# Two layers of an S5/Fourier backbone on one core: folded token transforms and a rebuilt beginning

## What was changed

- The token DFT uses the symmetry cos(2 pi k t/n) = cos(2 pi k (n-t)/n), sin the negative. ACT writes the projected head twice over, the first half ahead and the second half reversed, into a wider XF (`fold_out`, two activations for latent only, four with context, in place of one). `channels` adds both halves in PSUM with CW and a copy CWr whose imaginary part has the other sign, so it makes half as many token blocks from twice as many products each. `tokens` then has 4 products of 512 columns (and 2 of 256 for context). The middle token, the one without a partner, goes through `middle_tokens` and is added as a per-partition constant of alternating sign: `round_fourier` and `fourier_rest` take even and odd tokens separately (step 2).
- DFT tables: half loaded. Fourier work uses other PSUM banks; channels(0) no longer waits for all projections. `fourier_rest(0)` on DVE comes after quarter 2, ahead of quarter 3.
- FFN: yT isn't cleared; the first down group is copied.
- Beginning: the parameters are issued by SP and ACT, the context and x by POOL first of all; rides 0 to 3 follow without a wait. SP requests tiles 0 and 1 after x has landed, tile 2 after ride 3. Rides 4 to 7 are requested after tile 1 and xT; on TensorE they stand among the first two FFN tiles. DVE also copies the context part. Coefficients of chunks 0 to 3 are made after four rides, of 4 to 6 after five, of 7 after six. Of the S5 powers the second part comes after `pre_vector`; a new semaphore s_pow says that it is done, and ACT (before the first gate) and POOL wait for it. Rides 8 and 9 are requested earlier, before ACT's last two chunks of h.

```diff
+        def both_ways(n, dst, ahead, behind):
+            nc.tensor.matmul(dst, XF[:, n, ahead:ahead + 128], CW[:, n]..., start=True, stop=False)
+            return nc.tensor.matmul(dst, XF[:, n, behind:behind + 128], CWr[:, n]..., start=False, stop=True)
         def channels(n):
+            pe.wait_ge(proj_read, M.n0["proj_read"] + HC + n + 1)
+            for j in range(2):
+                ins = both_ways(n, ps[:, bank, 256 * j:256 * j + 256], LAT0 + 128 * j, LATR + 128 * j)
+            if not tok0:
+                ins = both_ways(n, ps[:, bank + 1, 0:256], 0, CTXR)
...
-                todo = [(b, a) for b in blocks for a in range(2)]
+            for k, (j, a) in enumerate(((0, 0), (0, 1), (1, 0), (1, 1))):
+                ins = nc.tensor.matmul(ps[:, bl, 0:SEQ], PQ[:, n, j, a, :], seqCS[:, a, j, :], ...)
+            if not tok0:
+                for a in range(2):
+                    ins = nc.tensor.matmul(ps[:, bc, 0:CTX], PQ[:, n, 2, a, :], ctxCS[:, a, :], ...)
...
         def fourier_rest(n):
+                for odd in range(2):
+                    at = slice(t0 + odd, t1, 2)
+                    ins = nc.vector.scalar_tensor_tensor(hL[:, HC + n, at], token_ps(M, n, v)[:, odd::2],
+                                                         pm[:, v, odd, n:n + 1], hH[:, HC + n, at]..., ALU.add,
+                                                         ALU.subtract)
...
             turn_back(q)
-        for n in range(HC - 1):
+            if q == 2:
+                fourier_rest(0)
+        for n in range(1, HC - 1):
             fourier_rest(n)
...
         gate_up(0, 0)
+        if F.ride0 == FIRST_RIDES:
+            sp.wait_ge(ada_first[START_RIDES - 1], 16)
         gate_up(1, 2)
...
+        def late_rides(place):
+            if place == 0:
+                late_ride(4)
+            elif place == 1:
+                ada_turn(pe, 4, 4, 128)
+                late_ride(5)
+            elif place == 2:
+                ada_turn(pe, 5, 5, 128)
+            elif place == 5:
+                pe.wait_ge(h_lo, KC)
+                ada_ride(pe, 6, 6, 0)
+                ada_ride(pe, 7, 7, 0)
+            elif place == 6:
+                ada_turn(pe, 6, 6, 128)
+        if F.ride0 == FIRST_RIDES:
+            first_groups(pe, F.base, 2, pre, late_rides)
+            pe.wait_ge(ada_taken, 6)
+            gate_up(2, 2, None)
+            ada_turn(pe, 7, 7, 128)
...
-        for m in range(KC):
-            nc.vector.memset(yT[:, m, F.tok0:TOK], 0.0).then_inc(down_read, 1)
...
     def start_pool(pool):
+        pool.dma_start(xin[:, 0:2, :], ctx_in...).then_inc(s_xctx, 16)
+        pool.dma_start(xin[:, 2:6, :], x...).then_inc(s_xin, 16)
...
         for R in range(FIRST_RIDES):
-            if R == 2:
-                pool.wait_ge(s_xin, 32)
-            if R >= 6:
-                pool.wait_ge(ada_used, R - 5)
+            if R == START_RIDES:
+                pool.wait_ge(raw_ready[1], 16)
+                pool.wait_ge(s_xlat, KC)
...
-        for R in range(FIRST_RIDES):        # TensorE: all eight rides and turns, before the FFN
...
-        pe.wait_ge(ada_taken, FIRST_RIDES)
+        ada_ride(pe, 0, 0, 0)
+        pre_tensor(pe, pres[0])
+        ada_ride(pe, 1, 1, 0)
+        ada_turn(pe, 0, 4, 0)
+        pre_spread(pe, pres[0])
+        ada_ride(pe, 2, 2, 0)
+        ada_turn(pe, 1, 5, 0)
+        ada_ride(pe, 3, 3, 0)
+        ada_turn(pe, 2, 4, 128)
+        ada_turn(pe, 3, 5, 128)
...
+        for n in range(2):                  # DVE, after the powers
+            split_lo(dve, n)
+        dve.wait_ge(ada_taken, START_RIDES)
+        coef_pre(dve, pres[0], 0, 4)
+        pre_vector(dve, pres[0])
+        split_lo(dve, 2)
+        make_fold(dve, FIRST_RIDES)
```

More of the change, by code:

```diff
@@ L221, in plink @@
         pool.wait_ge(pool_chain, counts["pool"])
-    ada_first = [sem(f"ada_first{i}") for i in range(6)]
+    ada_first = [sem(f"ada_first{i}") for i in range(8)]
     ada_ready = [sem("ada_ready0"), sem("ada_ready1")]
@@ L495, in first_groups @@
                 ins.then_inc(w_used, 1)
+            if between and (u == count - 1 if k < lead else k == KC - 1):
+                between(k if k < lead else lead + u)
     def ffn_sync(sp, F):
@@ L787, in next_ride @@
                 ada_dma(act, R)
-        if F.ride0 is not None:
+        if F.ride0 is not None and F.ride0 != FIRST_RIDES:
             act.wait_ge(h_lo, KC * F.pre.nth + KC)
@@ L810, in up @@
             split_hi(act, F.base + i + 3)
+        begins = F.ride0 == FIRST_RIDES
+        if begins:
+            take_rows(act, 6, 6, 0)
+            act.wait_ge(s_pow, 1)
         for j in range(2):
             gate(2 * j, 2 * j, j, None)
+            if begins:
+                take_turned(act, 6 + j, 6 + j, 128)
+            if begins and j == 0:
+                take_rows(act, 7, 7, 0)
             up(2 * j + 1, j)
@@ L1425, in pre_vector @@
         for m in range(first, KC):
+            if N.after is None and m in LATE_COEFS:
+                dve.wait_ge(ada_taken, LATE_COEFS[m][0])
+                coef_pre(dve, N, m, LATE_COEFS[m][1])
+                dsync(dve)
             if m >= 2:
@@ L1795, in proj @@
             else:
[L1796 to L1797 removed]
+                fold_out(m - HC, 2 * (m % 2)).then_inc(proj_read, 1)
             if m + 3 < 8:
@@ L2154, in start_scalar @@
         nc.scalar.activation(skipD[:].rearrange("p g l q -> p (g l q)"), ps[:, 6, 400:416], ACT.Copy).then_inc(s_parT, 1)
-        for v in range(2):
-            nc.scalar.activation(siluC[:, :, v], ps[:, 6, 384 + 8 * v:392 + 8 * v], ACT.Silu).then_inc(s_silu, 1)
         act.wait_ge(s_lam, 1)
@@ L2159, in start_scalar @@
         nc.scalar.activation(r8[:], lamT[:, 1, 0:64], ACT.Exp, scale=float(T8)).then_inc(s_trig, 1)
+        for v in range(2):
+            nc.scalar.activation(siluC[:, :, v], ps[:, 6, 384 + 8 * v:392 + 8 * v], ACT.Silu).then_inc(s_silu, 1)
         act.wait_ge(s_red, 1)
@@ L2260, in start_vector @@
         dlink(dve, tt(P8R[:], lt[:, 13, :], t0, ALU.mult))
-        dlink(dve, tt(P8I[:], lt[:, 14, :], t0, ALU.mult))
-        dsync(dve)
-        for n in range(SPLIT_SLOTS):
-            split_lo(dve, n)
-        dve.wait_ge(s_parT, 3)
-        dve.wait_ge(ada_taken, 2 * KC // RIDE + 1)
-        coef_pre(dve, pres[0])
-        pre_vector(dve, pres[0])
+        tt(P8I[:], lt[:, 14, :], t0, ALU.mult).then_inc(s_pow, 1)
     def end_tensor(pe, N):
```

319 lines of the change are left out of this document (186 added, 133 removed).

## The computation

```
for l in 0, 1:
  mod = silu(c) @ w_ada[l] + b_ada[l]            # one vector for latent, one for context; 9 chunks of 1024
  x = x + 0.5 * gate * rms(swiglu(shift + (1+scale) * rms(x)))         # first FFN, D_FF = 2816
  h = (shift + (1+scale) * rms(x)) @ w_in
  y = [ S5 scan both ways over h[:, :512], gelu, GLU | FNet over h[:, 512:] ] @ w_out
  x = x + gate * rms(y)
  x = x + 0.5 * gate * rms(swiglu(...))           # second FFN
FNet: real part of a 2-D DFT over (tokens, 128 channels of a head), then a 128x128 matrix per head
```

## Baseline

| what | us |
|---|---|
| median of three runs (lowest, highest) | 2696.45 (2695.09, 2696.85) |
| the profiled execution, its own time | 2699.14 |
| its span on the core | 2697.3 |
| TensorE busy in the span | 2620.2 (97%) |
| DVE, ACT, POOL busy | 1641.0, 718.1, 827.6 |
| mean granted TensorE clock | 0.996 |
| first FFN product, from the span's start | 58.97 |

### Profiler output for the unedited kernel

One profiled execution on the slowest core, in us unless ns is written; L12 is line 12 of the kernel. 1 busy time (PEld: TensorE's weight loads), 2 busy tenths in 40 slices (PEclk: granted clock), 3 DMA queues, 4 the chain that ended last, 5 costly groups with the idle time before them and its releaser, 6 DMA issues.

```text
span 2697.3 us, 40977 instructions
## 1 busy us (share of the span) xinstructions
PE 2620.2 (97%) x17108; PEld 2446.3 (91%) x17108; DVE 1641.0 (61%) x2293; ACT 718.1 (27%) x1022; POOL 827.6 (31%) x1292
## 2 busy tenths in 40 slices
PE   6999999999999999999999999999999999999998
PEld 4999999998969899999999899999999868788886
DVE  5688878867563677667666733443434684644444
ACT  5212212123314422112112412122113414322222
POOL 1268876832140200000000248677651051000001
PEclk9999999999999999999999999999999999999999
DMA  9534443453464143443442322222223556233331
GB/s 333 141 118 160 142 155 130 164 178 128 127 182 143 40 133 119 132 125 117 132 127 85 92 83 84 92 87 92 92 94 128 174 166 188 71 94 101 95 94 63
DMA packets 340466, 337.19 MB, mean 125 GB/s; under 512 B 52529, under 2 KB 311225, under 8 KB 336697
## 3 DMA queue, kind: packets, MB, share of 16 engines
q1 hardware_dynamic: 279224, 204.07, 25.8%
q10 hardware_dynamic: 51840, 77.07, 8.5%
q0 software_dynamic: 9216, 53.42, 5.3%
HBM read 290.02 MB, written 44.50 MB: 124 GB/s over the span
## 4 chain that ended last, share of the span: by engine, by line
PE 87%; DVE 7%; ACT 2%; issue 2%; POOL 1%; DMA 1%; SPq 0%; DVEq 0%; ACTq 0%; POOLq 0%
PE ps L464 78%; PE ps L1630 2%; POOL xT L1198 1%; PE ps L1655 1%; DVE hL L1403 1%; DVE tmpN L1399 1%; PE ps L1218 1%; PE ps L1233 1%; PE ps L613 1%; ACT wH L449 1%; PE ps L1644 1%; DMA xin<-in_x_dram 1%; PE ps L965 1%; PE ps L984 0%; DVE adaW L571 0%
## 5 line engine op out<-in xcount | busy, mean ns | idle before, releaser
L464 PE MATMUL ps<-hH,wH 128*128 128x384 f32 (+1 forms) x2928 | 1013.0, 346 | 6.6 <-DVE hL L1403 3.8
L464 PE MATMUL ps<-hH,wL 128*128 128x384 f32 (+1 forms) x2928 | 1004.9, 343 | 0.0
L464 PE MATMUL ps<-hL,wH 128*128 128x384 f32 (+1 forms) x2928 | 1004.5, 343 | 0.0
L456 DVE TENSOR_TENSOR wL<-raw,wH 128x1024 fp32r<-128x1024 f32 x300 | 389.3, 1309 | 476.1 <-ACT wH L449 474.7
L464 PEld LDWEIGHTS ps<-hH,wH 128*128 128x128 f32 x2928 | 550.1, 188 | 32.4 <-DVE hL L1403 6.3
L464 PEld LDWEIGHTS ps<-hH,wL 128*128 128x128 f32 x2928 | 550.1, 188 | 18.3
L464 PEld LDWEIGHTS ps<-hL,wH 128*128 128x128 f32 x2928 | 550.3, 188 | 17.8
L464 PE MATMUL ps<-midH,wH 128*128 128x384 f32 (+1 forms) x1232 | 424.9, 345 | 3.7 <-DVE yT L877 3.3
L449 ACT ACTIVATE wH<-raw 128x1024 fp32r<-128x1024 f32 x300 | 310.7, 1050 | 423.6 <-PE ps L464 406.8
L464 PE MATMUL ps<-midH,wL 128*128 128x384 f32 (+1 forms) x1232 | 422.2, 343 | 0.0
L464 PE MATMUL ps<-midL,wH 128*128 128x384 f32 (+1 forms) x1232 | 422.1, 343 | 0.0
(11 more groups left out here) (271 smaller groups left out, 2295.9 us busy)
## 6 DMA issues: line engine op xcount, KB each, us to landing
raw<-in_ffn_gu_dram SPq DMA_DIRECT2D x176, 512.0 KB, 3.8
adaW<-in_w_ada_dram ACTq DMA_DIRECT2D x40, 1536.0 KB, 6.9
raw<-in_ffn_down_dram SPq DMA_DIRECT2D x88, 512.0 KB, 3.6
x_d<-xT POOLq DMA_DIRECT2D x4, 3072.0 KB, 10.5
xT<-x_d POOLq DMA_DIRECT2D x4, 3072.0 KB, 11.5
W_d<-gW POOLq DMA_DIRECT2D x16, 512.0 KB, 3.6
VT_d<-gVT ACTq DMA_DIRECT2D x16, 512.0 KB, 3.0
raw<-in_w_in_dram SPq DMA_DIRECT2D x16, 512.0 KB, 5.4
```

The source lines that it names most:

```text
L456: nc.vector.tensor_tensor(wL[:, n % SPLIT_SLOTS, :], raw[:, n % RAW_SLOTS, :], wH[:, n % SPLIT_SLOTS, :].bitcast(f32), ALU.subtract).then_ ...
L464: ins = nc.tensor.matmul(dst, a, b, start=first and n == 0, stop=last and n == 3 * len(pairs) - 1)
```

## Measured

Faster: a run takes 0.78% less time than it did.

| | before | after |
|---|---|---|
| median of the runs, us | 2696.11 (4 runs, 2695.09 to 2696.85) | 2675.29 (4 runs, 2672.65 to 2676.27) |
| the profiled execution, us | 2699.14, span 2697.3 | 2672.65, span 2670.8 |
| mean granted clock in it | 0.996 | 0.990 |

The ratio is 0.9922, 95% interval 0.9904 to 0.9939: 20.8 us faster by the medians, where 29 were forecast and 2658 to 2679 was the range. The two profiled executions differ by more, 26.5: the one of before stood above all timed runs beside it, the one of after is the fastest of its four.

What follows compares the result with a forecast made beforehand. TensorE was taken as the bound, 87% of the last-ending chain, where not itself waiting. Gains of 11 (beginning), 17 (layer 0) and 1 (layer 1) sum to 29 us: median 2696.45 to 2667.5, range 2658 to 2679.

Steps and rivals of the forecast that it cites:

- Layer 0, 17: Layer 0's mixer: fourier_half(0) starts earlier, held by the states' chain; 17 us net gain, bounds 13 and 21.
- Layer 1, 1: Layer 1's mixer: 13.7 us of products removed, but another chain ends near; gain 1 us, bounds -2 and +4.
- A TensorE gap of 10 us or more before outputs(3): Sign of a right forecast in layer 1's mixer: TensorE idles there, about 12 us, for loads.
- Beginning, 11: Beginning through the fourth FFN tile: tile four ends at 85.4 against 96.5; 11 us gain, bounds 5 and 16.
- Every second column: Rival, both mixers: DVE's every-second-column work costs double, 3.5 us in all, giving 2671; chance 0.10.
- The products removed all show: Rival, both mixers: TensorE bounds and nothing waits, so 45 us gained with the beginning, giving 2651; chance 0.10.
- Slower by late rides: Rival, first FFN: rides 4 to 7 land late and TensorE stands; 2708 if ride 7 lands at 105; chance 0.04.
- The rule on cold bursts: Layer 1: matmul bursts waiting for DMA start cold; by that alone 0 to 2 us slower, sum 2 us higher.

Runs made afterwards that it cites:

- e4: Changed kernel without SP's wait for the fourth ride ahead of the third weight tile; 2674.9 us, ratio 0.9918.
- e5: Changed kernel plus 17 small unused products on the identity before outputs(0) of layer 1; 2676.14 us, ratio 0.9923.
- e12: Changed kernel with SP's three w_out tiles requested ahead of quarter 3's nine loads in both mixers, second measurement; 2669.47 us, ratio 0.9889.
- e10: e9 plus 14 small identity products behind the fourth ride's turn in the beginning; 2669.33 us, ratio 0.9892.
- e1: Kernel before with only the mixers' part of the change (folded projections, half the token products, new DVE order); 2683.46 us, ratio 0.9946.
- e2: Kernel before with only the beginning and first FFN's part of the change; 2689.44 us, ratio 0.9972.
- e9: e12 plus small identity products in layer 1, 17 before outputs(0) and 40 before outputs(3); 2669.07 us, ratio 0.9894.
- e11: e10 with 28 instead of 40 products before layer 1's outputs(3), and ACT issuing four of quarter 3's eight strip loads; 2666.69 us, ratio 0.9885.

## Afterwards

### Why the prediction was right, and where its sizes were off

**The range and the direction held; the size was 29 for 20.8.** Against its own yardstick, one profiled execution against another, 29 stands for 26.5.

- *Layer 0, 17*: 16.9 in the traces (18.2 up to B, less 1.3 for `fourier_half(0)`'s products at the low clock, both named). The mechanism was as written: `fourier_half(0)` 56.0 us behind proj(7) (56 forecast), TensorE 4.6 us early, waiting for the last `fourier_rest`, which hangs on SP's w_out tiles. Two terms missed and offset each other. SP's strips of quarter 3 began at 779.0, which with A's 9.2 added is 788.2 and not 789.6: `fourier_rest(0)` had 1.1 in front of DVE instead of 1.5, DVE's next six operations took 0.8 less than before, and the loads came 0.4 later in all, where 1.9 was reckoned. And from there to `fourier_half(0)` it took 19.0 and not 17.8, with 7.7 for the tile to land. The landing is the loose one: 9.75 in `e4`, and layer 0 then gains 2.4 less. In medians the folding gave 13.7 (11 to 18). Whether the rest, some 3 us, is such landings or the clock isn't settled, as each kernel has one profile.
- *Layer 1, 1*: 0.3, not told from nothing. "A TensorE gap of 10 us or more before outputs(3)" did not come in the changed kernel; `e5`, whose first outputs run at full clock, shows it. The step missed was that the low clock could outlast a 2.4 us wait by over 30 us of continuous work. It is why outputs(3) waited for TensorE and not for its loads, and why it, and not the chain of `fourier_rest`, ended last. That the size still came out small is partly luck: the sum had outputs(3) at the low clock behind idle time, the kernel had the outputs before it at the low clock, and by `e5` the two cost the same up to D.
- *Beginning, 11*: 9.2 between the profiles, 7.7 in medians. Starts were as reckoned, though x landed at 13.35 and not 12, and ride 7 at 58.7 and not 54 (first product 42.5 forecast, 42.75 measured; four rides taken by 38 to 40, 39.3 measured). The term that was mis-sized is TensorE's sum from there: it left out the low clock behind the wait for the first chunk of h, 1.6 to 1.9 for the first group and up to 0.9 for the ride behind it (1.85 in the changed kernel, 2.77 in `e12`). `e10` filled that wait and ended the tiles 2.2 to 2.7 earlier. A part of the 11 was also no gain of the change: 1.8 for the low clock of the earlier trace rows was counted in, and `e1` shows 1.6 of it absent in another execution.
- *Every second column*: 1.39 against 0.97 for a `fourier_rest` of 768 tokens, 0.87 against 0.68 for 512: 1.3 to 1.4 times, not double. That rival falls. The Trainium skill, page "SBUF — State Buffer", section "Door 1: The DMA port swizzle", says its remark on PSUM of matmuls; here it is DVE that reads.
- *The products removed all show*: falls. C to D is 0.3 less for 13.7 us of products, and `e5` shows TensorE idle for 9.5 us there.
- *Slower by late rides*: rides 6 and 7 had landed when TensorE came to them at 63.5; nothing of it was seen. (By the rival's own terms a ride at 105 makes 2710, not 2708.)
- *The rule on cold bursts* from the Trainium skill, page "TensorE: Matmul & The Clock Gate", section "HAM oscillation — how this bites in real kernels": the level did fall behind most of the waits named here, though not in `e1` before tile four nor in the profile of before ahead of tokens(2). By that rule layer 1 was to lose 0 to 2 us. C to D is 0.3 less than before in the changed kernel and in `e1`, and 0.7 more than in `e2`: neither a gain nor a loss can be told, as most of the slow products lay in time that TensorE would have idled.

Of the 8.2 between 29 and 20.8, some 2.5 lie in the terms (1.8 in the beginning, 0.7 in layer 1) and 5.7 between the two profiles and the medians. The step behind the larger part is that the sum was made to a single execution and then carried over to the median, with a clock loss taken as fixed (1.8) that `e1` shows absent. That accounts for 1.6; where the other 4 lie no run shows.

### What to carry to other kernels

Before products are taken out of a stage, read what else ends near its end: here 13.7 us of products in layer 1 were worth 0.3 at most, and three DMA requests moved ahead of nine others were worth 6 to 9. SP's program issues its requests one after another: what has long been free to load should stand before what waits for the newest result. And where single clock events are 1.6 us and the effect a few of them, one profile on each side isn't enough: compare stages over several kernels that share the code.

### What was not expected of the hardware

- The granted clock stayed at 1.2 GHz for about 34 us (2173 to 2207) while TensorE was busy without a gap, on the products of the outputs (10.6 us an output instead of 5.6), and came back during tokens(3). In `e5` the same products ran at 2.4 GHz throughout; there small products stood before them in place of the wait.
- The level fell while TensorE was already busy again: in `e9` at about 2202.7, after a wait from 2198.5 to 2200.5; in `e11` within outputs(2), which took 9.3 instead of 5.6, after a wait of only 0.65 us.
- The same wait of 2.9 us before tokens(2) cost 1.7 in one execution and nothing in another, with the same code.
- Four strips on a second queue beside four on the first landed no earlier than eight on one: 7.54 after the last request instead of 4.59.
